# Down projection in seven block products: all sums of blocks and residual additions moved from GpSimd to VectorE

## The diff under test

The functions that make the sums and additions on GpSimd are put on VectorE with the same operands, semaphores and waits (`pool.` becomes `dve.`), and GpSimd has nothing to do in the down projection. Their places in VectorE's queue are new. The weight sums, which GpSimd made for step x+4, are made for step x+3, at the head of iteration x. One of the functions and both schedules:

```diff
 GpSimd, removed:
-                def weight_sum(s):
-
-                    c, raw_ = s % FC, ws_raw[s % WS]
-                    pool.wait_ge(dw_in[s % WS], weight_loads(s))
-                    if product_of(s) == 5:
-                        ins = pool.tensor_tensor(out=raw_[:, 1, :], in0=raw_[:, 1, :], in1=raw_[:, 0, :], op=ALU.subtract)
-                    else:
-                        pool.wait_ge(dwl_ready, s - FC + 1)
-                        ins = pool.tensor_tensor(out=tsum[:, c, :], in0=tsum[:, c, :], in1=raw_[:, 1, :],
-                                                 op=ALU.add if product_of(s) == 6 else ALU.subtract)
-                    ins.then_inc(t_made, 1)
...
-                for c in range(FC):
-                    third_x(c)
-                for n in range(12):
-                    add_first(n)
-                for x in range(step(7, 0), step(3, 0)):
-                    p, c = product_of(x), x % FC
-                    if step(6, 0) <= x + 4 < step(3, 0):
-                        weight_sum(x + 4)
-                    if p == 7:
-                        second_x(c)
-                        if c < 7:
-                            first_x(c)
-                    if p == 6:
-                        if c < 4:
-                            first_x(7 + c)
-                        elif c < 8:
-                            take_seventh(c - 4)
-                    if p == 4 and 2 <= c < 6:
-                        add_both(c - 2)
-                    if step(4, 7) <= x < step(4, 7) + FC:
-                        fourth_x(x - step(4, 7))
 VectorE:
                 for x in range(2, STEPS):
-                    if product_of(min(x + 3, STEPS - 1)) == 7:
+                    p, c = product_of(x), x % FC
+                    ahead = product_of(min(x + 3, STEPS - 1))
+                    if ahead == 7:
                         third_weight((x + 3) % FC)
+                    elif ahead in (6, 4, 5):
+                        weight_sum(x + 3)
                     if x + 2 < STEPS:
                         weight_low(x + 2)
                     hidden_low(x)
                     if x == step(2, 0):
                         streams_out(0)
+                    if p == 2:
+                        third_x(c)
+                        add_first(c)
                     if x == step(7, 0):
                         streams_out(1)
-                    for p, after in ((2, 7), (4, 5)):
-                        if 0 <= x - step(after, 0) < 4:
-                            block_out(p, x - step(after, 0))
+                        add_first(FC)
+                    if p == 7:
+                        if c < 4:
+                            block_out(2, c)
+                        second_x(c)
+                    if p == 6:
+                        if c < 4:
+                            take_seventh(c)
+                        else:
+                            first_x(c - 4)
+                    if p == 4:
+                        if c < 4:
+                            add_both(c)
+                        elif c < 8:
+                            first_x(3 + c)
+                        else:
+                            fourth_x(c - 8)
+                    if p == 5:
+                        if c < 4:
+                            block_out(4, c)
+                        else:
+                            fourth_x(c - 1)
+                        if c == 10:
+                            fourth_x(10)
```

More of the change, by code:

```diff
@@ L1846, in _ @@
                                 third_sum(f + 1)
[L1847 to L1869, removed]
@@ L2232, in third_weight, with third_x, second_x @@
                                       ).then_inc(t3_made, 1)
+                def third_x(c):
+                    dve.wait_ge(hx_in[group(XG, c)], 32)
+                    dve.wait_ge(hy_in[group(YG, c)], 16)
+                    low = hidden_part(c, 1)[:, 0:WC]
+                    dve.tensor_tensor(out=low, in0=hidden_part(c, 0)[:, 0:WC], in1=low, op=ALU.subtract
+                                       ).then_inc(s3_made, 1)
+                def second_x(c):
+                    dve.wait_ge(dxl_ready, step(7, c) + 1)
+                    dve.wait_ge(hy_in[group(YG, FC + c)], 16)
+                    low = hidden_part(c, 1)[:, 0:WC]
+                    dve.tensor_tensor(out=low, in0=hidden_part(FC + c, 1)[:, 0:WC], in1=low, op=ALU.subtract
+                                       ).then_inc(s2_made, 1)
@@ new lines, in first_x, with fourth_x @@
+                def first_x(c):
+                    dve.wait_ge(s2_made, c + 1)
+                    up = hidden_part(c, 0)[:, 0:WC]
+                    dve.tensor_tensor(out=up, in0=up, in1=hidden_part(c, 1)[:, 0:WC], op=ALU.add).then_inc(s1_made, 1)
+                def fourth_x(c):
+                    up = hidden_part(FC + c, 0)[:, 0:WC]
+                    dve.tensor_tensor(out=up, in0=up, in1=hidden_part(c, 1)[:, 0:WC], op=ALU.subtract
+                                       ).then_inc(s4_made, 1)
@@ new lines, in weight_sum @@
+                def weight_sum(s):
+                    c, raw_ = s % FC, ws_raw[s % WS]
+                    dve.wait_ge(dw_in[s % WS], weight_loads(s))
+                    if product_of(s) == 5:
+                        ins = dve.tensor_tensor(out=raw_[:, 1, :], in0=raw_[:, 1, :], in1=raw_[:, 0, :], op=ALU.subtract)
+                    else:
+                        dve.wait_ge(dwl_ready, s - FC + 1)
+                        ins = dve.tensor_tensor(out=tsum[:, c, :], in0=tsum[:, c, :], in1=raw_[:, 1, :],
+                                                 op=ALU.add if product_of(s) == 6 else ALU.subtract)
+                    ins.then_inc(t_made, 1)
@@ new lines, in add_first, with take_seventh @@
+                def add_first(n):
+                    j, where = n // 3, n % 3
+                    tile, x = ((UPPER[j], 1), (LOWER[j], 0), (LOWER[j], 1))[where]
+                    dve.wait_ge(m_kept, j + 1)
+                    dve.wait_ge(back[tile], 16)
+                    dve.tensor_tensor(out=rows_of(tile, x), in0=rows_of(tile, x), in1=kept1[j][:], op=ALU.add
+                                       ).then_inc(first_added, 1)
+                def take_seventh(j):
+                    dve.wait_ge(m_kept, 4 + j + 1)
+                    dve.wait_ge(first_added, 12)
+                    dve.tensor_tensor(out=rows_of(UPPER[j], 1), in0=rows_of(UPPER[j], 1), in1=kept2[j][:],
+                                       op=ALU.subtract).then_inc(seventh_added, 1)
@@ L2234, in weight_low, with add_both @@
+                def add_both(j):
+                    dve.wait_ge(m_kept, 8 + j + 1)
+                    dve.tensor_tensor(out=rows_of(LOWER[j], 0), in0=rows_of(LOWER[j], 0), in1=kept2[j][:],
+                                       op=ALU.add).then_inc(both_added, 1)
                 def weight_low(s):
```

## What the kernel has to compute

```python
def swiglu(x, w_gate_up, w_down):
    gate, up = jnp.split(x @ w_gate_up, 2, axis=-1)
    return (jax.nn.silu(gate) * up) @ w_down

h = h + swiglu(rms_norm(h, g_ffn[l]), w_gate_up[l], w_down[l])
```

## Baseline

| what | value |
|---|---|
| time, median of three runs | 3189.1 us |
| profiled execution, its own time | 3199.06 us |
| its span | 3197.3 us |
| TensorE matmul busy | 2928.6 us (92%) |
| VectorE busy | 1697.6 us (53%) |
| ScalarE busy | 1207.5 us (38%) |
| GpSimd busy | 1187.1 us (37%) |
| mean granted TensorE clock | 0.968 |
| TensorE idle ahead of matmuls of the down projections, ended by VectorE's low hidden part | 100.5 us |

### Profiler output for the unedited kernel

How to read it: one execution, slowest core, us unless ns; L and a number is a source line. 1 busy time by engine, 2 the same in 40 slices (tenths; PEclk the granted TensorE clock), 3 DMA queues, 4 the chain that set the end, 5 groups by cost and what they waited for, 6 DMA issues and landing times. The chain is left out here.

```text
span 3197.3 us, 47959 instructions
## 1 busy us (share of the span) xinstructions
PE 2928.6 (92%) x17652; PEld 2619.4 (82%) x17652; DVE 1697.6 (53%) x3044; ACT 1207.5 (38%) x2588; POOL 1187.1 (37%) x1364
## 2 busy tenths in 40 slices
PE   8999799979899999878899997997989999997787
PEld 6877688868899999756678886887879999996566
DVE  3223188865655555466642221887575555546565
ACT  4223277733322222323343232776242222223234
POOL 1000288834445444247400001332434544434562
PEclk9999899989999999989999998999999999999899
DMA  4799577644632221642327885776322222246233
GB/s 161 169 217 248 174 258 250 214 138 135 194 97 82 64 83 49 234 144 77 99 89 195 251 203 200 264 261 206 110 87 76 79 67 83 63 143 199 95 97 124
DMA packets 459831, 477.80 MB, mean 149 GB/s; under 512 B 38432, under 2 KB 351808, under 8 KB 455376
## 3 DMA queue, kind: packets, MB, share of 16 engines
q1 hardware_dynamic: 459600, 474.75, 48.4%
HBM read 322.60 MB, written 165.81 MB: 153 GB/s over the span
## 5 line engine op out<-in xcount | busy, mean ns | idle before, releaser
L213 PE MATMUL ffn_bank<-ffn_x,ffn_w 128*128 128x320 f32 (+1 forms) x2464 | 734.3, 298 | 17.4 <-DVE ffn_p L2214 6.2
L214 PE MATMUL ffn_bank<-ffn_x,ffn_w 128*128 128x320 f32 (+1 forms) x2464 | 732.2, 297 | 0.0
L215 PE MATMUL ffn_bank<-ffn_x,ffn_w 128*128 128x320 f32 (+1 forms) x2464 | 732.1, 297 | 0.0
L213 PEld LDWEIGHTS ffn_bank<-ffn_x,ffn_w 128*128 128x128 f32 x2464 | 470.3, 191 | 19.9 <-issue 14.0
L214 PEld LDWEIGHTS ffn_bank<-ffn_x,ffn_w 128*128 128x128 f32 x2464 | 470.7, 191 | 0.1
L215 PEld LDWEIGHTS ffn_bank<-ffn_x,ffn_w 128*128 128x128 f32 x2464 | 470.4, 191 | 0.0
L213 PE MATMUL ffn_bank<-ffn_dw,ffn_dx 128*128 128x512 f32 x704 | 293.5, 417 | 109.1 <-DVE ffn_dx L2242 100.5
L214 PE MATMUL ffn_bank<-ffn_dw,ffn_dx 128*128 128x512 f32 x704 | 286.7, 407 | 0.0
L215 PE MATMUL ffn_bank<-ffn_dw,ffn_dx 128*128 128x512 f32 x704 | 286.7, 407 | 0.0
L213 PEld LDWEIGHTS ffn_bank<-ffn_dw,ffn_dx 128*128 128x128 f32 x704 | 139.3, 198 | 167.0 <-issue 87.9
L1798 POOL TENSOR_TENSOR ffn_s<-ffn_s,ffn_p 128x256 f32<-128x256 f32 x88 | 74.8, 850 | 336.0 <-DVE ffn_p L2223 336.0
(11 more groups left out here) (281 smaller groups left out, 6731.9 us busy)
## 6 DMA issues: line engine op xcount, KB each, us to landing
ffn_dr<-in_w_down SPq DMA_DIRECT2D x198, 256.0 KB, 2.8
ffn_raw<-in_w_gate_up SPq DMA_DIRECT2D x88, 512.0 KB, 5.2
ffn_ar<-attn_turned SPq DMA_DIRECT2D x36, 512.0 KB, 5.4
fox_ks<-k_split SPq DMA_DIRECT2D x16, 1088.0 KB, 5.1
band_ks<-k_split SPq DMA_DIRECT2D x16, 1088.0 KB, 5.1
hidden<-ffn_s SPq DMA_DIRECT2D x44, 288.0 KB, 2.1
hidden<-ffn_u SPq DMA_DIRECT2D x44, 288.0 KB, 2.3
qkvw_raw<-in_w_a_in SPq DMA_DIRECT2D x5, 2048.0 KB, 9.6
```

The lines of the kernel that those rows point to most:

```text
L213: pe.matmul(out, xh, wh, start=first, stop=False, skip_group_check=joined)
L214: pe.matmul(out, xh, wl, start=False, stop=False, skip_group_check=joined)
L215: return pe.matmul(out, xl, wh, start=False, stop=last, skip_group_check=joined)
```

## Expected

What feeds TensorE in the down projections was taken to set the time. Per projection 16 + 7 - 9, about 14 us; twice, 28 us, a little less for product 7: likeliest 3213 us, between 3190 and 3240.

## Timing with the edit

Run time went up by 0.72%.

The kernel after takes 3215.04 us (median of 19 runs, 3199.45 to 3235.51) against 3191.69 us for the kernel before (19 runs, 3184.29 to 3206.53): ratio 1.0072, 95% interval 1.0053 to 1.0090. It is 23 us slower. The profiled execution has a span of 3220.4 us, 23.1 us over that of before.

The account below looks back on a forecast made before the run.

Parts of the forecast that it names:

- the loop: Products 6 and 4: load, sum, low weights, low hidden parts, matmuls close over two steps; 8.4 us, 4.2 each against 3.45.
- More where the clock falls: Products 6 and 4: steps take more than 4.2 us where the clock falls in TensorE's gaps; no size given.
- checked against product 7: Product 7, its sum already on VectorE three steps ahead: 52.5 us over 10 steps, 5.2 each, read as the same loop.
- Product 5's loss: Weight sums of product 5 moved to VectorE: an estimated 0.6 us on 11 steps, 7 us per projection.
- Product 2's gain: Product 2, GpSimd quiet: VectorE's operations shorten, steps go from 5.1 to 3.7 us, some 9 us back in each projection.
- The sum, 28 us slower: Both down projections: about 14 us lost in each, twice, 28 us, a little less for product 7.
- The three terms: Per projection: 16 us lost in products 6 and 4, 7 in product 5, 9 gained in product 2; about 14 lost.
- lost contention: Product 7 loses its contention with GpSimd, making the 28 us a little less; no number given.
- The strongest way to the other side: Products 6 and 4 loop at about 3.5 us, products 2 and 7 gain; near 3175 us; chance of faster 0.13.

## Review

### Why the prediction was right

The prediction put the kernel after at 3213 us, between 3190 and 3240, because of a loop through a wait for a load; the direction, the time and the loop came out as forecast, the loop's price in part by luck. The kernel after is slower by 23 us (3191.69 to 3215.04 us) because the weight sums of products 6, 4 and 5 were put at the head of VectorE's iteration, ahead of the low hidden part that TensorE waits for next. The sum waits for a load that can start only when TensorE ends the step two before, so load, sum, low weights, low hidden part and matmuls form a loop over two steps: 4.7 us and 3.0 to 4.6 us of matmuls, against 2 x 3.45 us for the two steps before. Moving these sums alone made the kernel 56 us slower (3250.51 against 3194.12 us). Putting them behind the low hidden part, with all the rest of the change in place, made it 57 us faster than the kernel before (3136.72 against 3194.12 us). The rest of the change was a gain.

Point by point:

- The loop was right, its price in part luck. The forecast for products 6 and 4 was 4.2 us a step in place of 3.45, 16 us in a projection; measured were 4.07 and 4.29 in the first (from 3.47 and 3.62) and 4.36 and 4.35 in the second (from 3.40 and 3.53), which is 13.9 and 19.5 us. But the forecast had 5.4 us from load to matmul, of which 0.5 for issue, and 3.0 of matmuls at full clock, 8.4 for a round of two steps. A round at full clock took 7.62 us (4.7 and 3.0), 3.8 a step. What brings the mean above 4 are mainly rounds in which the granted clock fell to its lower level, as the one of 9.26 us. "More where the clock falls" was said, but without a number: one term was too long, and another was missing.
- The loop was checked against product 7, whose sums were on VectorE before: 52.5 us between the first and the last sum, read as 5.2 us for each of its steps. That reading was wrong. The sums are made three steps ahead, so the stretch takes in the slow last steps of product 2; product 7's own steps took 4.4 us. The forecast of 4.2 was added up from the pieces and does not rest on it.
- Product 5's loss was estimated at 0.6 us a step, 7 us; it was 0.2 in one projection and 0.9 in the other, 6 us on average. The spread goes with the mean granted clock in product 5: 0.89 before and 0.93 after in the first projection, 1.00 and 0.88 in the second.
- Product 2's gain was right. The forecast was 5.1 to 3.7 us on some seven steps, 9 us; measured was 9 us in each projection, 7 of it on the first seven steps, which went from 4.5 to 3.4 or 3.5 us each. With only product 2's work moved, the kernel gained 14 us in two projections (3192.60 to 3178.73). The last four steps still take 5.9 to 6.1 us on average (6.4 to 6.6 before), because the first sums of product 7 stand in VectorE's queue there and wait up to 4.9 us each for their loads, which the prediction did not say. With all sums behind the low hidden parts they take 4.8, and product 2 as a whole 3.94 a step.
- The sum, 28 us slower, was 5 us too much. In the profiled executions the projections lost 4.3 and 19.9 us, 24.2 together, and the rest of the program, which runs the same code, took 1.1 us less. The three terms together measured 13.4 us in a projection, against 14. Product 7, for whose lost contention the forecast had "a little less" and no number, gained 3.8 us in one projection and lost 0.7 in the other, where the mean granted clock in it was 0.86.
- The strongest way to the other side, a loop of only 3.5 us a step because one block is loaded instead of two, was about half right: at full clock the loop took 3.8 us a step, between that and the 4.2 of the forecast. The load was shorter (2.6 against 3.05 us), but even at 3.8 us a step products 6 and 4 lose against 3.45, and the clock fell besides.

Two other explanations fell. VectorE was not overloaded: with the same operations in another order it is busy 87% of products 6 and 4 and the kernel is faster, while with the sums made one step earlier, same work again, the loop closes over one step of 10 us and the kernel takes 3603.07 us. And the additions of kept products don't hold its queue: in the trace of the kernel after VectorE waited ahead of none of them, and given back to GpSimd they made the kernel slower still (3232.71 us).

The Trainium skill (TensorE: Matmul & The Clock Gate, Architectural detail: the array is 16× 32×32, not 1× 128×128) says that VectorE's queue is strictly first in, first out. The traces agree: nothing behind a weight sum started before its load had landed, 30.5 us of waiting on 15 sums in products 6 and 4 of the second projection.

The same page (HAM oscillation — how this bites in real kernels) says that waits for loads between groups of matmuls bring the clock down, and that the matmuls then pay for the wait a second time. The traces agree: 3.03 us for 12 matmuls at full clock, 5.5 us in the kernel whose sums were made four steps ahead, where the mean granted clock was 0.67.

### What to carry to other kernels

Before work is moved to an engine that runs in order, ask where in its queue the moved operation's wait will stand, and what behind it the critical engine needs sooner. Write the loop down (slot freed, load, each operation on the way, matmuls) and divide it by the number of steps that it spans: here four steps ahead gave 10 us a step, three steps ahead and in front 4.3 on average, the same sum behind the operation that is needed next about 2.9. Work ahead of time in front of urgent work is not prefetching; put what is needed next first, and then moving the work to the other engine was a gain of 92 us (3101.02 against 3192.60 us).

### What the runs showed of the hardware

VectorE operations with both inputs in SBUF take about as long as GpSimd's while GpSimd works there: in product 2 of the kernel before they began 1.7 us after each other, 0.6 us where GpSimd is idle; GpSimd's own took 1.3 to 1.8 us there. The second line holds two operations. VectorE's timeline there (start us, us, operation):

```profile
2929.17 1.79 DVE L2236 TENSOR_TENSOR ffn_dw<-ffn_dr,ffn_dw 128x512 fp32r<-128x512 f32 x1
2930.88 3.06 DVE L2242 TENSOR_TENSOR ffn_dx<-ffn_hxb,ffn_dx 128x576 fp32r<-128x576 f32 x2
2933.87 1.78 DVE L2236 TENSOR_TENSOR ffn_dw<-ffn_dr,ffn_dw 128x512 fp32r<-128x512 f32 x1
```

Of VectorE's operations in that stretch the one that reads PSUM and adds to SBUF is not slowed (count | busy us, mean ns):

```profile
L2253 DVE TENSOR_TENSOR all_h<-ffn_bank,all_h 128x512 f32<-128x512 f32 x1 | 0.7, 679 | 0.0
```

The Trainium skill (SBUF — State Buffer, SBUF: two separate sides) says that a VectorE operation with two SBUF inputs and a GpSimd operation that reads SBUF exclude each other for a whole instruction. The rows agree, as far as one operation without a second SBUF input can show it. What had not been expected is how much eight such GpSimd additions in a projection cost a kernel of 3.1 ms: 15 to 17 us, in two kernels.

The executions of one kernel differ by the clock that they were granted: the kernel after ran from 3199.45 us at a mean clock of 0.971 to 3235.51 us at 0.959. The kernel whose sums were made four steps ahead, nearly always at the lower level in products 6 and 4, varied least (3601.63 to 3604.68 us). That the clock is all of the spread is not shown.
